# Reordering GpSimd's share of a delta-net head and two TensorE fill counts in a two-layer hybrid block

### What does this kernel compute?

```python
q, k, v = silu(dwconv(p[6]))                 # 8 heads x 128; q and k are l2-normalised
decay = where(incl, exp(gc_i - gc_j), 0)
a_mat = where(strict, (k * beta) @ k.T * decay, 0)      # lower triangular
sol   = triangular_solve(I + a_mat, [v * beta, k * beta * exp(gc)])
attn_intra = (q @ k.T) * decay                          # the inner products
for chunk: v_new = u - w @ s
           o = (q * exp(g)) @ s + attn_intra @ v_new
           s = s * exp(g_last) + (k * exp(g_last - g)).T @ v_new
y = rmsnorm(o, g) * silu(gate)
```

### Which lines change?

GpSimd's list is reordered: in a round the second `edges`, `lower_parts`, the two `low_squares` and the first weight panel's low part now come before the inner products `IT`, which come after that panel; the masks follow. Both squares go through the same half of the scratch `hsq`, because the other half lies on the inner products' input, so the second waits for the first one's low part. GpSimd also takes the fourth panel (the gate's) at the end of its round, and VectorE no longer takes it between the query's norm and the Gram matrix. On TensorE `rest` goes from 3 to 1 and the first `fill` from 4 to 6, so the key's Gram product is issued two dense products sooner and the number of dense products in a round is the same.

```diff
--- before.py
+++ after.py
@@ -524,10 +524,12 @@
                     f, k = l * DNH + b, 4 * (l * (DNH - 1) + b - 1) + 2 * n + 2
                     x, a = (kraw, 0) if n == 0 else (qkv[:, 0, :], c0)
                     pool.wait_ge(E["silu_ready"], 3 * f + n + 1)
-                    pool.tensor_tensor(hsq[:, n, a:T], x[:, a:T], x[:, a:T], ALU.mult).then_inc(E["low_square"], 1)
+                    if n:
+                        pool.wait_ge(E["low_square"], k - 2)
+                    pool.tensor_tensor(hsq[:, 0, a:T], x[:, a:T], x[:, a:T], ALU.mult).then_inc(E["low_square"], 1)
                     pool.wait_ge(E["low_square"], k - 1)
                     pool.wait_ge(E["hsq_ready"], 2 * f + n + 1)
-                    pool.tensor_tensor(square_lo[n][:, a:T], hsq[:, n, a:T], square_hi[n][:, a:T].bitcast(f32),
+                    pool.tensor_tensor(square_lo[n][:, a:T], hsq[:, 0, a:T], square_hi[n][:, a:T].bitcast(f32),
                                        ALU.subtract).then_inc(E["low_square"], 1)
 
                 def tail(b):
@@ -553,22 +555,23 @@
                         edges(b + 1, 0)
                     if after:
                         tail(b - 1)
+                    if follow:
+                        edges(b + 1, 1)
+                    lower_parts(o)
+                    if follow:
+                        low_squares(b + 1, 0)
+                        edges(b + 1, 2)
+                        low_squares(b + 1, 1)
+                    split(P[("head", l)][0] + b + 2, 0)
                     pool.wait_ge(E["kq_ready"], o + 1)
                     for d in range(2):
-                        if follow and d:
-                            edges(b + 1, 1)
                         pool.wait_ge(E["dt_ready"], 2 * o + d + 1)
                         pool.tensor_tensor(IT[:, d, c0:T], KQs[:, c0:T], DT[:, d, c0:T], ALU.mult).then_inc(E["it_ready"], 1)
-                    lower_parts(o)
-                    if follow:
-                        edges(b + 1, 2)
-                        for n in range(2):
-                            low_squares(b + 1, n)
-                    split(P[("head", l)][0] + b + 2, 0)
                     if follow:
                         masked(o + 1)
                         split(P[("head", l)][0] + b + 2, 1)
                         split(P[("head", l)][0] + b + 2, 2)
+                        split(P[("head", l)][0] + b + 2, 3)
 
                 for n in range(3):
                     edges(0, n)
@@ -1772,9 +1775,6 @@
                     dve.tensor_copy(hb[:, :], tab[:, ds(b, 1), :].rearrange("p a n -> p (a n)")).then_inc(E["hb_ready"], 1)
                     k_norm(l, b)
                     q_norm(l, b)
-                    if output:
-                        dve.wait_ge(lo_ready, 4 * (P[("head", l)][0] + b + 1) + 3)
-                        split(P[("head", l)][0] + b + 1, 3)
                 if front:
                     dve.wait_ge(E["gram"], f + 1)
                     dve.tensor_tensor(c4d(Gs), c4d(bank[4][:, :]), bc(cst[:, C_OFF:C_OFF + 128], TC, 128), ALU.mult).then_inc(E["gs_ready"], 1)
@@ -2365,7 +2365,7 @@
                 cs = [c for c in range(TC) if 128 * c >= c0]
                 sl = lambda c: slice(128 * c, 128 * c + 128)
                 o, f = l * DNH + b - 1, l * DNH + b
-                fill = ((4, 2, 6) if c0 else (4, 4, 6)) if output else (8, 10, 6)
+                fill = ((6, 2, 6) if c0 else (6, 4, 6)) if output else (8, 10, 6)
                 if front:
                     if not output:
                         keep_busy(3 if l else 2, 7)
@@ -2483,7 +2483,7 @@
                     project(4 if d else 1)
 
                 if follow:
-                    ahead, amid, behind, rest = (0, 3, 3, 3), (2, 2, 2, 2), (2, 2, 0, 1) if c0 else (1, 0, 0, 1), 3
+                    ahead, amid, behind, rest = (0, 3, 3, 3), (2, 2, 2, 2), (2, 2, 0, 1) if c0 else (1, 0, 0, 1), 1
                 else:
                     w = 2 if c0 else 1
                     ahead, amid, behind, rest = (0, 3 * w, 3 * w, 3 * w), (4 * w,) * 4, (3 * w, 3 * w, 3 * w, 1), 8 * w
```

### What does the profiler show before the change?

How to read it: one execution, slowest core, us unless ns; L and a number is a source line. 1 busy time by engine, 2 the same in 40 slices (tenths; PEclk the granted TensorE clock), 3 DMA queues, 4 the chain that set the end, 5 groups by cost and what they waited for, 6 DMA issues and landing times.

```text
span 2961.9 us, 50479 instructions
## 1 busy us (share of the span) xinstructions
PE 2909.3 (98%) x17768; PEld 2435.2 (82%) x17768; DVE 1924.5 (65%) x3475; ACT 1443.2 (49%) x2408; POOL 452.9 (15%) x391
## 2 busy tenths in 40 slices
PE   8999999999999999999999999999999999999998
PEld 5888887887887788888888888888888889799887
DVE  4777767767535834445665766657777766766777
ACT  5222257777546732234222242222688867744654
POOL 0000016566201000001000010000255531000000
PEclk9999999999999999999999999999999999999999
DMA  7544521111221022233444434444222224155554
GB/s 288 192 169 175 182 93 51 64 64 50 79 92 65 23 100 100 92 107 102 177 149 157 170 128 170 157 148 170 87 71 71 71 72 153 41 181 174 168 180 156
DMA packets 101847, 365.64 MB, mean 123 GB/s; under 512 B 11217, under 2 KB 12881, under 8 KB 101585
## 3 DMA queue, kind: packets, MB, share of 16 engines
q1 hardware_dynamic: 98384, 353.02, 34.7%
q10 hardware_dynamic: 3328, 10.81, 1.1%
HBM read 362.67 MB, written 1.11 MB: 123 GB/s over the span
## 4 chain that ended last, share of the span: by engine, by line
PE 85%; DVE 4%; ACT 3%; issue 3%; POOL 3%; DMA 1%; SPq 0%; POOLq 0%; DVEq 0%; ACTq 0%
PE bank L2162 67%; PE bank L2141 4%; PE bank L2143 2%; PE bank L2726 1%; PE bank L2508 1%; PE bank L2699 1%; PE bank L2712 1%; PE bank L2519 1%; PE bank L2498 1%; DVE wlo L1350 1%; PE bank L2439 1%; PE bank L2531 1%; POOL lower_parts L518 1%; POOL wlo L492 1%; PE bank L2436 1%
## 5 line engine op out<-in xcount | busy, mean ns | idle before, releaser
L613 ACT ACTIVATE whi<-raw 128x1024 fp32r<-128x1024 f32 x518 | 546.7, 1058 | 991.8 <-PE bank L2162 964.5
L2162 PE MATMUL bank<-uh,whi 128*128 128x512 f32 (+1 forms) x2688 | 1002.1, 373 | 8.5 <-POOL wlo L492 2.0
L2162 PE MATMUL bank<-ul,whi 128*128 128x512 f32 (+1 forms) x2688 | 979.9, 365 | 0.0
L2162 PE MATMUL bank<-uh,wlo 128*128 128x512 f32 (+1 forms) x2688 | 979.2, 364 | 0.0
L1350 DVE TENSOR_TENSOR wlo<-raw,whi 128x1024 fp32r<-128x1024 f32 x476 | 583.3, 1226 | 368.2 <-ACT whi L613 353.5
L2162 PEld LDWEIGHTS bank<-uh,whi 128*128 128x128 f32 x2688 | 508.9, 189 | 99.4 <-issue 23.4
L2162 PEld LDWEIGHTS bank<-uh,wlo 128*128 128x128 f32 x2688 | 508.8, 189 | 71.9 <-issue 3.4
L2162 PEld LDWEIGHTS bank<-ul,whi 128*128 128x128 f32 x2688 | 509.3, 189 | 70.9 <-issue 4.0
L482 POOL TENSOR_TENSOR scr<-scr 128x512 f32<-128x512 f32 (+1 forms) x36 | 51.5, 1431 | 1920.7 <-ACT scr L655 1920.7
L2162 PE MATMUL bank<-bh,whi 128*128 128x512 f32 (+1 forms) x930 | 340.1, 366 | 0.8 <-DVE bl L2081 0.8
L2162 PE MATMUL bank<-bl,whi 128*128 128x512 f32 (+1 forms) x930 | 337.6, 363 | 0.0
(11 more groups left out here) (317 smaller groups left out, 3858.5 us busy)
## 6 DMA issues: line engine op xcount, KB each, us to landing
raw<-stream SPq DMA_DIRECT2D x520, 512.0 KB, 3.3
ada_raw<-stream SPq DMA_DIRECT2D x132, 512.0 KB, 4.3
gc_row<-gc_rows ACTq DMA_DIRECT2D x16, 512.0 KB, 3.6
m<-stream SPq DMA_DIRECT2D x5, 512.0 KB, 12.7
h<-h_in SPq DMA_DIRECT2D x1, 2048.0 KB, 11.2
cst<-consts SPq DMA_DIRECT2D x1, 1104.0 KB, 8.6
lmat<-stream SPq DMA_DIRECT2D x2, 512.0 KB, 12.1
gc_row<-stream SPq DMA_DIRECT2D x2, 512.0 KB, 12.2
```

The lines of the kernel that those rows point to most:

```text
L613: act.activation(whi[:, j, :], raw[:, j, :], ACT.Copy).then_inc(hi_ready, 1)
L2162: last = mm(bank[j if to is None else to][:, c0:c1], w(t, a), x[:, t, c0:c1], start=n == 0, stop=n == 3 * kts - 1)
```

### What were the times without the change?

| | |
|---|---|
| time, median of 3 runs (lowest to highest) | 2963.6 us (2961.6 to 2964.61) |
| profiled execution: time, span | 2963.65 us, 2961.9 us |
| TensorE busy | 2909.3 us, 98% |
| VectorE busy | 1924.5 us, 65% |
| ScalarE busy | 1443.2 us, 49% |
| GpSimd busy | 452.9 us, 15% |
| granted TensorE clock | 0.998 |
| one round of heads, first layer / second layer | 43.8 us / 37.3 us |
| GpSimd busy in one first-layer round | 27.53 us of 43.80 |

### What was predicted before the run?

TensorE was taken to bound the heads; near 6 us from seven first-layer rounds plus 2 to 3 us from the second layer gave 8 to 9 us saved, so likeliest 2955.3 us, range 2951.5 to 2960.5.

### Did it help?

The kernel now needs 0.79% more time.

The changed kernel takes 2986.97 us (median of four runs, 2981.68 to 2989.02) against 2963.35 us, also of four: a ratio of 1.0079, with an interval from 1.0066 to 1.0092. It is 23.6 us slower, and the predicted range ended at 2960.5 us.

A forecast was written before the change was run, and what follows sets the result against it.

The forecast's parts named there:

- the three hand-overs from GpSimd: First-layer rounds: inner products moved behind them bring each about 2.1 us sooner, removing TensorE waits of 0.88 us a round.
- The inner products and the masks have room: Inner products end about 1.5 us before the scan reads them; masks, moved about half a microsecond, stay ahead of ScalarE's exponentials.
- The gate panel fits on GpSimd at the round's end: GpSimd's round end: the panel goes into the 2.8 us in which GpSimd waited for ScalarE's squares.
- The second layer gains 0.3 to 0.45 us a round: Removing VectorE's 1.22 us panel saves VectorE about 0.4 us, TensorE 0.3 to 0.45; 2 to 3 us over seven rounds.
- The gains of both layers add up to 8 to 9 us: Whole kernel: near 6 us from first-layer rounds plus 2 to 3 us from second-layer rounds, nearly all expected.
- The strongest way to the other side: GpSimd's fourth panel delays the output's low square, 0.5 to 1 us in 14 rounds, near 2970 us; slower had chance 0.06.

### Why was the prediction wrong?

The main cause: GpSimd's low part of the gate panel, one instruction of 2.35 to 2.4 us, now runs exactly when VectorE starts on the next head's norms, and the VectorE instruction that it meets there, with all its inputs in SBUF, doesn't end before it. The 48-column table copy grew from a median of 0.19 to 1.77 us, the key's norm came late, and TensorE stood 1.1 us (first layer) and 1.7 us (second layer) a round before the key's Gram product. With this panel alone given back to VectorE the changed kernel took 2962.66 instead of 2986.97 us; with it alone moved, the old kernel took 2980.0 us instead of 2962.37; cut into four instructions on GpSimd, it cost only 3.1 us over that with it on VectorE (2965.76 us). With the copy taken off VectorE the key's norm was held in its place (a median of 2.28 us instead of 0.69) and the kernel took 2984.53 us.

- *TensorE bounds the kernel, and the three hand-overs from GpSimd (the low parts of two square sums and of one weight panel) cost 0.88 us a round in the first layer.* These waits went as said, and the gain was a little larger: with the panel back on VectorE a first-layer round fell by 1.13 us, from 43.76 to 42.63. The two dense products moved have no part in it: with the counts put back too it was 42.62 us.
- *The inner products and the masks have room.* Right for the changed kernel: no engine waited for the inner products in its rounds, and ScalarE waited once for the masks, for 2.3 us, where it had waited once for 1.1 us before.
- *The gate panel fits on GpSimd at the round's end, in the 2.8 us in which it waited for ScalarE's squares.* This is the step that failed. It was checked against GpSimd's own list only. The panel did fit there: the output's low square still started 0.3 us after ScalarE's square, and TensorE didn't wait for it. But the slot was free only on GpSimd's side: VectorE's copy and the key's norm, which all read from SBUF, stood in the same 2.4 us, and the copy was held for 1.5 us in the first layer and 1.9 us in the second. In the old kernel GpSimd's panels had ended 0.45 us ahead of the copy in the second layer (2242.25 against 2242.70 us). The profile before had a sign of it, with the engines the other way round: GpSimd's low part of the output square took a mean of 1.69 us, where the same operation on the same size took 1.29 elsewhere in the round. It had started at 616.75 under VectorE's panel, which ran to 617.32 us:

```profile
616.10 1.22 DVE L1350 TENSOR_TENSOR wlo<-raw,whi 128x1024 fp32r<-128x1024 f32 x1
...
616.75 1.70 POOL L546 TENSOR_TENSOR bl<-m,bh 128x512 fp32r<-128x512 f32 x1 [2.81 <-ACT m L940]
```

- *The second layer gains 0.3 to 0.45 us a round, as VectorE loses 1.22 us of work.* Wrong, twice over. The freed 1.22 us were outweighed by the 1.9 us for which the copy was held. What they are worth by themselves no run shows: with the panel in four pieces VectorE was rid of it but still held in the second layer, by 0.26 us at the copy and 0.52 us at the query's norm, and TensorE's waits at the second level-0 product came to 1.1 us over six rounds, as before. And the reordering itself cost: the prediction never looked at the third edge correction, which came behind the key's low square, so that VectorE's last convolution waited 0.75 us for it. With the panel back on VectorE a second-layer round was 38.26 us against 37.32 before; with the edges also put first it was 37.53.
- *The gains of both layers add up to 8 to 9 us.* They cancel: 1.13 us gained in a first-layer round stands against 0.94 lost in a second-layer one, and the changed kernel without the panel's move is level with the old one (ratio 1.0002, 0.9992 to 1.0011).
- *The strongest way to the other side is a late low square of the output, near 2970 us.* It named the right instruction, the fourth panel, but the wrong victim: the loss ran through VectorE, and was 1.4 us and 1.8 us a round (44.00 less 42.63, 40.1 less 38.26, with the panel on GpSimd and on VectorE). Seven rounds of each make 22.5 us of the 24.3 measured between these two kernels. The rest is less than what the two falls of the clock told below add to the profiled execution, 3.4 us. Nor could that path have cost in 14 rounds: GpSimd takes the low part of the output's square in the first layer alone, 7 times in all.

### What carries over to other kernels?

Before work goes to GpSimd, look at what VectorE does in the same microseconds, and not only at what GpSimd has to do: here a copy of 0.19 us and a norm of 0.69 us with their inputs in SBUF lasted until the GpSimd instruction beside them ended, while the scan's instructions with an input in PSUM kept their 0.34 to 0.35 us. Where the two must overlap, try GpSimd's instruction in pieces, which gave back 21 of 24 us here; in a trace, look for an instruction whose duration has grown and whose end falls on the other engine's end, since the chain of waits calls such time "issue". And when a list of an in-order engine is reordered, check every consumer of every entry that moves, the small ones too.

### What did the runs show of the hardware that was not expected?

The hold lasts for one instruction and not for a run of them. In the changed kernel the copy came during the third of three whole panels and ended with it; with pieces of 256 columns VectorE's instructions went in between GpSimd's, and both engines lost some time (3.78 us for four pieces on GpSimd, 0.76 us for the copy). A piece took 0.72 us at the shortest, so four that meet nothing would take about 2.9 us, an estimate: cutting alone adds about 0.5 us to the 2.4, and the rest is GpSimd waiting.

In two of the second-layer rounds of the changed kernel, TensorE's granted clock fell just after the gap before the key's product. Stretches of one round in which it didn't fall and of one in which it did (columns: stretch, its length, busy time of TensorE, its weight loads, VectorE, ScalarE and GpSimd with instructions, granted clock, DMA share, GB/s):

```profile
2250.80:2252.80 2.00, 1.95 (x15) 1.85 (x16) 1.05 (x3) 0.32 (x1) 0.00 (x0) 1.00 0.75 240
2290.90:2292.90 2.00, 1.96 (x9) 1.96 (x10) 0.33 (x1) 0.00 (x0) 0.00 (x0) 0.54 0.68 223
2292.90:2294.40 1.50, 1.50 (x7) 1.21 (x6) 1.37 (x4) 0.52 (x2) 0.00 (x0) 0.50 0.13 52
```

A granted clock of 1.00 is the 2.4 GHz level and 0.50 the 1.2 GHz one. The gaps of the two rounds shown were alike, 1.72 us idle in front of the key's product, and both rounds had the same work before it. At the lower level the eight matmuls of the Gram product take 1.80 us (1.72 in the other such round) to the next one's start instead of 0.99, and the two rounds took 41.74 and 41.88 us instead of 40.1, so the fall cost another 1.6 to 1.8 us in each. Why one gap was followed by a fall and its neighbour wasn't is open. The profile of the kernel before has no such fall in its rounds of heads.
